# Turning the normed input, the keys and the normed head outputs by DMA in a hybrid decoder layer

## The edit

Three helpers on SyncE issue DMA transposes: `hTd` (`xn` to `hT`, tiles 4 to 15), `kTd` (`Kh` to `KhT`, one for each pair) and `onTd` (`on` to the new tile `onTb`, one for each tile, sample included). TensorE's turns of the same data and VectorE's evictions of them are gone; the input tiles 0 to 3, the sample's input and the sample's keys are still turned on TensorE. `Kh` and `KhT` become single buffers. Whoever waited for TensorE's turn now waits for the DMA. The lists of all five engines are put in a new order; the lists of the pairs 2 to 6 are shown.

```diff
+        onTb = sb("onTb", [128, 2, 512], BF16)
-        KhT = sbn(2, "KhT", [128, 512], BF16)
+        KhT = sb("KhT", [128, 8, 128], BF16)
 # tensor: feat, rows
-                w.wait_ge(v_hT, xo(TILES[r][1]) + 1)
+                if r < 2:
+                    w.wait_ge(v_hT, xo(TILES[r][1]) + 1)
+                else:
+                    w.wait_ge(d_hT[0], 16 * (r - 1))
+                    w.wait_ge(d_hT[1], 16 * (r - 1))
 # tensor: scores
-                take(TB)
-                w.wait_ge(g_Kh, r + 1)
-                kT_of(Kh[r % 2], t0, t_kT)
-                freed[TB] = (v_KhT, i + 1)
 # tensor: o_u
-                w.wait_ge(v_KhT, i + 1)
+                w.wait_ge(d_kT, 16 * (i // 2 + 1))
-                    mm = e.matmul(banks[UB][:, hs(h)], KhT[i % 2][:, hs(h)], Vt[i % 4][:, hs(h)], start=True, stop=True)
+                    mm = e.matmul(banks[UB][:, hs(h)], KhT[:, 2 * h + i % 2, :], Vt[i % 4][:, hs(h)], start=True, stop=True)
-            def onT(i):
...
 # tensor: pairs 2 to 6
-                o_turn(r), mix(s), F(r, 0), scores(a), F(r, 1), scores(b), o_u(a), state(r, 0), ZA(r, 0), onT(s), Q(r, 0), out(s, 0), out(s, 1)
-                mix(a), Q(r, 1), onT(a), state(r, 1), o_u(b), ZA(r, 1), ZB(r, 0), mix(b), out(a, 0), out(a, 1), ZB(r, 1), state(r, 2), U(r, 0)
-                onT(b), xT(n0), U(r, 1), state(r, 3), out(b, 0), V(c), V(d), out(b, 1), I(c), xT(n1), I(d)
+                o_turn(r), mix(s), F(r, 0), scores(a), F(r, 1), scores(b), o_u(a), state(r, 0), ZA(r, 0), Q(r, 0), mix(a), out(s, 0), out(s, 1)
+                Q(r, 1), o_u(b), state(r, 1), ZA(r, 1), ZB(r, 0), mix(b), out(a, 0), out(a, 1), ZB(r, 1), state(r, 2), U(r, 0), U(r, 1), out(b, 0)
+                V(c), state(r, 3), V(d), out(b, 1), I(c), I(d)
 # scalar: xsq
-                w.wait_ge(t_xT, x)
+                if i > 4 and i != SI:
+                    w.wait_ge(d_hT[(i - 1) % 2], 16 * ((i - 1) // 2 - 1))
+                else:
+                    w.wait_ge(t_xT, x)
 # scalar: pairs 2 to 6
-                osq(s), fsq(z), s0c(r, 0), s0c(r, 1), F(r, 0), fsc(z), F(r, 1), osq(a), oq(r, 0), ln(r), ZA(r, 0), fsq(s), s0c(r, 2), Q(r, 0)
-                oq(r, 1), Q(r, 1), xsq(n0), osq(b), s0c(r, 3), ZA(r, 1), ZB(r, 0), fsc(s), exps(r), ZB(r, 1), fsq(a), oq(r, 2), U(r, 0), oq(r, 3)
-                U(r, 1), fsc(a), gvv(c), xsq(n1), gvv(d), vh(c), vh(d)
+                s0c(r, 0), osq(s), fsq(z), F(r, 0), s0c(r, 1), fsc(z), F(r, 1), osq(a), oq(r, 0), ln(r), ZA(r, 0), fsq(s), s0c(r, 2), Q(r, 0)
+                Q(r, 1), oq(r, 1), osq(b), ZA(r, 1), xsq(n0), ZB(r, 0), fsc(s), exps(r), s0c(r, 3), ZB(r, 1), fsq(a), oq(r, 2), U(r, 0), fsc(a)
+                U(r, 1), oq(r, 3), xsq(n1), gvv(c), gvv(d), vh(c), vh(d)
 # vector: mixA
-                w.wait_ge(t_onT, y + 1)
+                w.wait_ge(d_onT[y % 2], 16 * (y // 2 + 1))
-                    op = e.scalar_tensor_tensor(mixT[y % 2][:, h, :], onT_ps[:, hs(h)], ghn[:, h:h + 1], z, ALU.mult, ALU.mult)
+                    op = e.scalar_tensor_tensor(mixT[y % 2][:, h, :], onTb[:, y % 2, hs(h)], ghn[:, h:h + 1], z, ALU.mult, ALU.mult)
 # sync: new
+            def hTd(i):
+                r, t0 = i // 2, 128 * (i % 2)
+                p = TILES[r - 2][1]
+                for full in (t_F, t_Q, t_ZA, t_ZB, t_U):
+                    w.wait_ge(full, p + 1)
+                w.wait_ge(t_V, xo(p) + 1)
+                w.wait_ge(t_I, xo(p) + 1)
+                w.wait_ge(g_xn, 3 * (xo(i) + 1))
+                e.dma_start_transpose(out=hT[r % 2][:, :, t0:t0 + 128], in_=xn[:]).then_inc(d_hT[i % 2], 16)
+            def kTd(r):
+                w.wait_ge(g_Kh, r + 1)
+                if r >= 1:
+                    w.wait_ge(t_u, TILES[r - 1][1] + 1)
+                e.dma_start_transpose(out=KhT[:], in_=f2(Kh[:])).then_inc(d_kT, 16)
+            def onTd(i):
+                y = yo(i)
+                w.wait_ge(v_on, y + 1)
...
+                e.dma_start_transpose(out=onTb[:, y % 2, :].rearrange("v (h t) -> v h t", h=4), in_=on[y % 2][:]).then_inc(d_onT[y % 2], 16)
 # sync: pairs 2 to 6
-                xl(n0), s0x(r, 0), xr(s), xr(a), xl(n1), st(z), xr(b), st(s), s0x(r, 1), s0x(r, 2), s0x(r, 3), st(a)
+                xr(s), xl(n0), onTd(s), xl(n1), onTd(a), s0x(r, 0), xr(a), st(z), st(s), s0x(r, 1), onTd(b), hTd(n0), xr(b), hTd(n1), s0x(r, 2)
+                kTd(r), s0x(r, 3), st(a)
```

More of the change, by code:

```diff
@@ L138, in build_nc @@
         Kt = sbn(2, "Kt", [128, 4, 256], BF16)
-        Kh = sbn(2, "Kh", [128, 4, 256], BF16)
+        Kh = sb("Kh", [128, 4, 256], BF16)
+        onTb = sb("onTb", [128, 2, 512], BF16)
         sza = sbn(2, "sza", [128, 4, 256], BF16)
@@ L204, in build_nc @@
                s0buf[2][:],
-               f32view(Qt[1], "p h t -> p (h t)"), f32view(Kt[1], "p h t -> p (h t)"), f32view(Kh[1], "p h t -> p (h t)"),
+               f32view(Qt[1], "p h t -> p (h t)"), f32view(Kt[1], "p h t -> p (h t)"), f32view(onTb, "p y t -> p (y t)"),
                f32view(sza[1], "p h t -> p (h t)"), f32view(gu[1], "p h t -> p (h t)"),
@@ L224, in build_nc @@
         a_xsq, g_xn, t_xT, v_hT = (sem(n) for n in ("a_xsq", "g_xn", "t_xT", "v_hT"))
+        d_hT = [sem("d_hT%d" % k) for k in range(2)]
+        d_kT = sem("d_kT")
+        d_onT = [sem("d_onT%d" % k) for k in range(2)]
         t_F, t_Q, t_ZA, t_ZB, t_U, t_V, t_I = (sem("t_" + n) for n in ("F", "Q", "ZA", "ZB", "U", "V", "I"))
@@ L235, in build_nc @@
             "v_kkS", "a_lnS", "v_scanS", "a_epS", "a_enS", "v_dcS", "g_QS", "g_KS", "g_KhS", "g_PmS"))
-        t_sc, v_sTm, t_kT, v_KhT, v_Spb, t_o, t_u, v_S = (sem(n) for n in ("t_sc", "v_sTm", "t_kT", "v_KhT", "v_Spb", "t_o", "t_u", "v_S"))
+        t_sc, v_sTm, v_Spb, t_o, t_u, v_S = (sem(n) for n in ("t_sc", "v_sTm", "v_Spb", "t_o", "t_u", "v_S"))
         a_osq, v_rso, g_rso, v_on, t_m, v_t1, g_P, g_mixB = (sem(n) for n in ("a_osq", "v_rso", "g_rso", "v_on", "t_m", "v_t1", "g_P", "g_mixB"))
-        t_onT, v_mixA, t_out, v_res, a_fsq, v_rsf, g_rsf, a_fsc, g_y = (sem(n) for n in (
-            "t_onT", "v_mixA", "t_out", "v_res", "a_fsq", "v_rsf", "g_rsf", "a_fsc", "g_y"))
+        v_mixA, t_out, v_res, a_fsq, v_rsf, g_rsf, a_fsc, g_y = (sem(n) for n in (
+            "v_mixA", "t_out", "v_res", "a_fsq", "v_rsf", "g_rsf", "a_fsc", "g_y"))
         t_scS, v_sTmS, t_kTS, v_KhTS, a_s0b, v_KhTm, t_q, a_oq, t_uq, v_snew, t_oT = (sem(n) for n in (
@@ L249, in build_nc @@
         kT_ps = banks[TB][:, 0:256].bitcast(BF16)
-        onT_ps = banks[TB][:, 256:512].bitcast(BF16)
         def following(r):
@@ L325, in rows @@
                 bk = proj_bank((g, i))
-                w.wait_ge(v_hT, xo(i) + 1)
+                if i < 4 or i == SI:
+                    w.wait_ge(v_hT, xo(i) + 1)
+                else:
+                    w.wait_ge(d_hT[i % 2], 16 * (i // 2 - 1))
                 weights_in(g)
@@ L489, in I @@
                 rows(G_I, i, t_I, v_I)
[L491 to L494, removed]
+            xT(0), xT(1), F(0, 0), F(0, 1), xT(SI), FS(), QS(), Q(0, 0), Q(0, 1), prepare(), ZA(0, 0), ZA(0, 1), ZAS(), ZB(0, 0), ZB(0, 1), ZBS()
@@ L495, in tensor @@
+            U(0, 0), US(), U(0, 1), V(0), scores_sample(), V(1), V(SI), I(0), xT(2), I(1), I(SI), xT(3), scores(0), F(1, 0), F(1, 1), scores(1)
+            state(1, 0), o_u(0), ZA(1, 0), Q(1, 0), mix(0), Q(1, 1), ZA(1, 1), o_u(1), state(1, 1), mix(1), ZB(1, 0), out(0, 0), out(0, 1), ZB(1, 1)
+            state(1, 2), U(1, 0), U(1, 1), out(1, 0), state(1, 3), out(1, 1), V(2), V(3), I(2), I(3)
             for r in range(2, NR - 1):
                 (a, b), (c, d), (n0, n1), s = TILES[r - 1], TILES[r], following(r), SI if r == SQ else None
-                o_turn(r), mix(s), F(r, 0), scores(a), F(r, 1), scores(b), o_u(a), state(r, 0), ZA(r, 0), onT(s), Q(r, 0), out(s, 0), out(s, 1)
@@ L498, in tensor @@
-                mix(a), Q(r, 1), onT(a), state(r, 1), o_u(b), ZA(r, 1), ZB(r, 0), mix(b), out(a, 0), out(a, 1), ZB(r, 1), state(r, 2), U(r, 0)
-                onT(b), xT(n0), U(r, 1), state(r, 3), out(b, 0), V(c), V(d), out(b, 1), I(c), xT(n1), I(d)
-            scores(12), F(7, 0), F(7, 1), scores(13), o_u(12), Q(7, 0), Q(7, 1), ZA(7, 0), mix(12), o_u(13), onT(12), ZA(7, 1), mix(13), ZB(7, 0)
-            out(12, 0), ZB(7, 1), out(12, 1), U(7, 0), onT(13), U(7, 1), out(13, 0), V(14), V(15), out(13, 1), I(14), I(15), scores(14), scores(15)
@@ L502, in tensor @@
-            o_u(14), mix(14), mix(15), onT(14), o_u(15), out(14, 0), out(14, 1), onT(15), out(15, 0), out(15, 1)
+                o_turn(r), mix(s), F(r, 0), scores(a), F(r, 1), scores(b), o_u(a), state(r, 0), ZA(r, 0), Q(r, 0), mix(a), out(s, 0), out(s, 1)
+                Q(r, 1), o_u(b), state(r, 1), ZA(r, 1), ZB(r, 0), mix(b), out(a, 0), out(a, 1), ZB(r, 1), state(r, 2), U(r, 0), U(r, 1), out(b, 0)
+                V(c), state(r, 3), V(d), out(b, 1), I(c), I(d)
```

(84 more changed lines are left out.)

## The computation

```python
h = rms_norm(x, norm_g)
q, f, i, z_a, u, v, z_b = split(h @ w_in)          # 7 groups of 512 columns
# group A: HGRN2 recurrence, 4 heads of 128
forget = lb + (1 - lb) * sigmoid(f);  k = 1 - forget
o_a = chunked_recurrence(silu(q), log(forget), k, i, s0)   # S_t = diag(f_t) S_{t-1} + k_t v_t^T, o_t = S_t^T q_t
o_a = rms_norm(o_a, hgrn_norm_g) * silu(z_a)
# group B: spatial gating over chunks of 128 rows
v_n = layer_norm(gelu(v))
o_b = gelu(u) * (W_causal @ v_n + b_s) * silu(z_b)
y = rms_norm(x + concat(o_a, o_b) @ w_out, final_norm_g)
# outputs: y of prompt and sample, the final states, the last chunk's v_n
```

## Where the time went without the edit

| what | value |
|---|---|
| median of 3 runs | 419.38 us (418.15 to 436.53) |
| profiled execution | 414.31 us, span of its slowest core 412.4 us |
| TensorE busy | 339.3 us (82%) |
| VectorE, ScalarE, GpSimd busy | 272.0, 270.9, 209.0 us (66%, 66%, 51%) |
| DMA | 57.63 MB, 43.7% of 16 engines' time |
| chain that ended last | TensorE 44%, ScalarE 13%, VectorE 11%, issue 11%, DMA 9%, GpSimd 6% |

### Profiler output for the unedited kernel

How to read it: one execution, slowest core, us unless ns; L and a number is a source line. 1 busy time by engine, 2 the same in 40 slices (tenths; PEclk the granted TensorE clock), 3 DMA queues, 4 the chain that set the end, 5 groups by cost and what they waited for, 6 DMA issues and landing times.

```text
span 412.4 us, 9150 instructions; the slowest of 8 cores (403.5 to 412.4 us)
## 1 busy us (share of the span) xinstructions
PE 339.3 (82%) x2880; PEld 240.2 (58%) x2880; DVE 272.0 (66%) x631; ACT 270.9 (66%) x525; POOL 209.0 (51%) x183
## 2 busy tenths in 40 slices
PE   0179949487789987998999899998999999997480
PEld 0068846156565765567756775675757757763430
DVE  0439263675956895479857985778478758956850
ACT  2439786735973768559775977488758865995232
POOL 2220070522487336564666466818973775476254
PEclk9999887799999989899999999999999999999686
DMA  7999999856332227230733072602151110500322
GB/s 190 326 254 288 213 351 286 242 199 173 126 103 84 98 49 257 79 130 28 255 104 129 27 255 72 238 0 105 52 206 56 48 52 3 197 8 1 129 77 102
DMA packets 36914, 57.63 MB, mean 140 GB/s; under 512 B 2946, under 2 KB 20226, under 8 KB 36868
## 3 DMA queue, kind: packets, MB, share of 16 engines
q1 hardware_dynamic: 36868, 57.05, 43.7%
HBM read 43.15 MB, written 13.89 MB: 138 GB/s over the span
## 4 chain that ended last, share of the span: by engine, by line
PE 44%; ACT 13%; issue 11%; DVE 11%; DMA 9%; POOL 6%; SPq 3%; POOLq 1%; DVEq 0%; ACTq 0%
PE bank L308 19%; PE bank L451 12%; PE bank L330 8%; DMA s0buf<-s 3%; SPq L1124 3%; DMA xres<-w_in 2%; DMA xin<-xs 2%; ACT xn L526 2%; POOL xn L1007 2%; DVE kk L763 2%; DVE xres L953 2%; ACT mixT L678 1%; DVE Spb L870 1%; ACT Tt L542 1%; ACT L542 1%
## 5 line engine op out<-in xcount | busy, mean ns | idle before, releaser
L308 PE MATMUL bank<-hT,w_in_sb 128*128 128x256 bf16 x1280 | 156.8, 281 | 10.1 <-DVE w_in_sb L740 5.2
L308 PEld LDWEIGHTS bank<-hT,w_in_sb 128*128 128x128 bf16 x1280 | 126.7, 101 | 31.8 <-issue 13.0
L330 PE MATMUL bank<-w_in_sb,hT 128*128 128x512 bf16 x272 | 64.1, 386 | 5.6 <-DVE w_in_sb L740 5.6
L451 PE MATMUL bank<-w_out_sb,mixT 128*128 128x512 bf16 x272 | 64.0, 384 | 4.0 <-POOL mixT L1108 1.9
L1074 POOL TENSOR_TENSOR rso<-rso,mhalf 128x4 f32<-128x4 f32 x17 | 21.9, 1287 | 69.7 <-DVE rso L907 69.7
L330 PEld LDWEIGHTS bank<-w_in_sb,hT 128*128 128x128 bf16 x272 | 26.6, 99 | 36.9 <-issue 7.7
L451 PEld LDWEIGHTS bank<-w_out_sb,mixT 128*128 128x128 bf16 x272 | 26.2, 99 | 33.5 <-issue 6.1
L1089 POOL TENSOR_TENSOR xres<-xres,gf_bc 128x1024 f32<-128x1024 f32 x17 | 40.0, 2352 | 9.7 <-ACT xres L685 9.6
L953 DVE TENSOR_TENSOR xres<-bank,xres 128x512 f32<-128x512 f32 x34 | 22.9, 688 | 30.7 <-PE bank L451 30.0
L1108 POOL TENSOR_TENSOR mixT<-t,gu 128x512 bf16<-128x512 bf16 x16 | 23.2, 1450 | 20.8 <-DVE t L927 20.8
L633 ACT ACTIVATE vhat<-gv,vrs 128x512 bf16<-128x512 f32 x16 | 13.0, 813 | 27.0 <-DVE vrs L823 27.0
(11 more groups left out here) (155 smaller groups left out, 692.5 us busy)
## 6 DMA issues: line engine op xcount, KB each, us to landing
xin<-xp SPq DMA_DIRECT2D x16, 512.0 KB, 5.9
xres<-xp SPq DMA_DIRECT2D x16, 512.0 KB, 5.0
yp<-xres SPq DMA_DIRECT2D x16, 512.0 KB, 3.0
xres<-w_in SPq DMA_DIRECT2D x20, 256.0 KB, 7.6
s0buf<-s SPq DMA_DIRECT2D x16, 256.0 KB, 3.1
ss_o<-s0buf SPq DMA_DIRECT2D x16, 256.0 KB, 2.3
mixT<-w_in SPq DMA_DIRECT2D x8, 256.0 KB, 7.6
s0buf<-w_in SPq DMA_DIRECT2D x5, 256.0 KB, 8.7
```

The costliest lines, as they stand in the source:

```text
L308: mm = e.matmul(banks[bk][:, bl * 256:(bl + 1) * 256], w_in_sb[:, c, col:col + 128], hT[r % 2][:, c, :], start=(c == 0), stop=(c == 7))
L330: mm = e.matmul(banks[bk][:], src[:, c, :], w_in_sb[:, c, 512 * g:512 * g + 512], start=(c == 0), stop=(c == 7))
L451: mm = e.matmul(banks[bk][:], mixT[yo(i) % 2][:, c, :], w_out_sb[:, c, 512 * hf:512 * hf + 512], start=(c == 0), stop=(c == 7))
```

## On the chip

Slower: a run takes 4.9% more time than it did.

The changed kernel takes 440.05 us (median of 4 runs, 435.44 to 441.0), the kernel before 418.76 us. The ratio is 1.0492, interval 1.0395 to 1.0589: slower.

A forecast was written before the change was run, and what follows sets the result against it. The prediction took TensorE, busy 90% or more of nearly every slice between about 95 and 385 us, as the bound. With 15 + 4 us saved and 15 to 17 lost to latency, it forecast 418 us, range 402 to 440.

The forecast's parts named there:

- not on the bound: The copies that VectorE loses were taken not to limit the kernel's time, so no gain was counted.
- the strongest way to slower: Transposes landing at 8.7 us like a loaded move, stalling four pairs by 5.7 us, two by about 2.5; near 435 us.
- chance of 0.34 for slower: Whole kernel: chance given to slower by over 2%; within 2% got 0.33, faster by over 2% 0.33.
- Latency of the input's turn: Input transposes in pairs still carrying sample states: landing put at 5 us, stalling 2 us in each of four, 8 us.
- the prediction's own formula: Input transposes of 256 KB: one landing L after its issue stalls the next pair by L - 3 us.
- Latency of the outputs' turn: Output turns: about 10 us of cover against an about equal chain, 4 to 6 us lost; last two uncovered, 3 us.
- The 4 us that the prediction saved on waits at the output turns: TensorE's waits at the output turns, 5.1 us, can go as well; counted as 4 us in the sum.
- TensorE's saving: Input, key and output turns leave TensorE: 8.2 + 6.3 + 6.7 = 21 us as upper bound, 15 us counted for overlap.
- savings of 19 and losses of 15 to 17: Whole kernel: 15 + 4 us saved on TensorE's turns and waits, 15 to 17 us lost to latency; within noise of no change.

## Afterwards

### Why the prediction was wrong

**The main cause.** The change made VectorE read both inputs of the gating from SBUF, where one had come from PSUM, and here such an instruction waited while GpSimd's long products ran. The gating went from a mean of 340 to 745 ns, the projection's wait for it from 1.8 to 27.9 us. With the DMA turn kept and the operand alone moved back to PSUM the kernel took 421.88 us, 1.0166 of before where the change is 1.0492: 3.3 of the 4.9%, some 13 us. The other way round, the kernel before with that operand alone moved to SBUF took 428.3 and 429.7 us in the runs that its ratio of 1.035 counts. The Trainium skill has this rule in "SBUF — State Buffer", section "Who interferes with whom": a Vector instruction with two SBUF inputs contends with a GpSimd instruction that reads SBUF, and the one that issues later blocks until the other ends. The trace agrees: four gatings of about 340 ns took 4.76 us beside two GpSimd products of 2.19 us each, and every one of the 17 slow gatings ended 0.15 us after a GpSimd operation, while the 47 others kept to 335 to 350 ns. With the operand in PSUM all of them did (332 to 352 ns), beside GpSimd too.

**What failed.** The prediction counted what VectorE loses (its copies, "not on the bound") and never asked what the DMA turn does to the operand of the instruction that reads the result. In this kernel the turn on TensorE left its result in a PSUM bank, the DMA turn in an SBUF tile. VectorE's part was thus put at nothing, and it cost 26.1 us of VectorE's time and some 13 us of the kernel's. This cost is nowhere in the sum, and none of its rivals named it; the strongest way to slower was a DMA turn that lands after 8.7 us, and the turns landed after 2.8 to 3.4 us in the median. Its chance of 0.34 for slower was no foresight of this cause.

**Latency of the input's turn: too high.** It was put at 5 us with 8 us of stalls, 2 us in each of four pairs, beyond some 3 us that other work covers. The turns landed after 3.3 us in the median. TensorE waited 0.3 us for them, and 3.6 us in the kernel with the outputs alone put back on TensorE, where the gating is not slow. By the prediction's own formula a landing of 3.3 us stalls some 0.3 us a pair, so the landing was the term that was too long.

**Latency of the outputs' turn: about right, by a chain not seen in full.** The prediction gave it 4 to 6 us in the pairs and 3 us at the end. With the outputs alone put back on TensorE the kernel took 413.36 us, 8.5 us less than with their DMA turn and a PSUM operand (0.997 against 1.0166; by the two intervals I estimate 3 to 13 us). That difference is net of the TensorE time that the DMA turn frees. The 4 us that the prediction saved on waits at the output turns came back in another place: with the PSUM operand TensorE still waited 13.9 us for the gating behind the DMA turn, where it was 1.8 us before. Part of the loss is SyncE's list: a turn was issued at 209.89 us, when the state store issued at 203.72 had landed. How much is the list and how much the landing was not separated.

**TensorE's saving: too high.** 15 us were counted for all three turns. Two runs with the same lists, with and without the DMA turns of input and keys, are 0.997 and 1.0078 of before: 1.1%, about 4.5 us with intervals that just miss each other, where these turns held 14.5 us of busy time by their groups. The bound on TensorE was read too strongly, as a busy share of 90% or more in nearly every slice: of the 28 slices between 92.8 and 381.5 us 19 are there, the others at 7 or 8 tenths. TensorE's line of the page before (busy tenths in 40 slices):

```profile
PE   0179949487789987998999899998999999997480
```

And the groups' busy time did not leave TensorE whole: from the kernel before to the one with the outputs alone put back its busy time fell by 5.0 us, from 339.3 to 334.3, and its idle time rose by 3.4 us, from 73.1 to 76.5. Which other engine then sets the pace is not shown. Loading the residual input earlier took a VectorE wait of 10.9 us away and brought nothing (1.0007, interval 0.9964 to 1.005).

**The new order** alone, all turns on TensorE, costs 0.8% (1.0078, interval 1.0032 to 1.0123); the prediction had nothing for it.

The steps multiply to the result by their definition: 1.0078 for the order, 0.989 for input and keys (with their single buffers), 1.020 for the outputs' latency, 1.032 for the gating's operand, 1.049. The forecast of 418 us rested on savings of 19 and losses of 15 to 17; the savings and the input's stalls were put too high, and the largest loss was missing.

### What to carry to other kernels

When a transpose moves from TensorE to DMA and its result with it from PSUM to SBUF, as here, look up every instruction that reads it. Where VectorE then has two SBUF inputs while GpSimd is busy half of the span, expect it to stand behind GpSimd's longest operations. Turns that nobody awaits soon (the keys: 3.4 us to land in the median, 1.1 us waited) suit the DMA; a turn in the middle of a dependency chain pays the landing and whatever its list issues and awaits before it. Take a removed group's busy time as a gain only in part: here 14.5 us of it took 5.0 us off TensorE's busy time, and some 4.5 us off the kernel's time against the same lists.

### What the runs showed of the hardware

A DMA transpose of 128x1024 bf16 took 3.3 to 3.4 us from issue to landing in the median, one of 128x512 2.8 us (2.3 to 6.4), and each held SyncE's queue for about 1.2 us; packets rose from 36914 to 67281, for 7.5 MB more.

The last two projections ran at a lower granted clock than before. After, in windows (us, TensorE busy, granted clock, DMA share, GB/s):

```profile
411.10:415.20 4.10, 1.86 (x16) 0.50 0.15 34
415.20:421.50 6.30, 6.20 (x16) 0.58 0.23 62
421.50:423.50 2.00, 0.00 (x0) 1.00 0.00 0
423.50:428.90 5.40, 5.30 (x16) 0.68 0.15 61
```

The same stretch before:

```profile
388.00:391.90 3.90, 2.58 (x21) 0.50 0.00 1
391.90:396.60 4.70, 4.70 (x21) 0.78 0.19 56
396.60:398.50 1.90, 0.15 (x3) 1.00 0.02 4
398.50:402.20 3.70, 3.61 (x16) 1.00 0.35 142
```

While TensorE waited for the turned output, busy 1.86 of 4.10 us, the granted clock was 0.50, the lower level of 1.2 GHz; the 16 matmuls that followed took 6.21 us, at 0.58, and the next 16 took 5.31 us, at 0.68, in the chain. Before, the clock ahead of them was 0.50 as well, with TensorE busy 2.58 of 3.90 us, but they took 4.52 us at 0.78 and 3.63 us at 1.00. This is 3.4 us at the end that no row of the added work holds. That the wait for the turn caused it is not shown: no run changed it alone. Over the whole kernel the 272 matmuls of the output projection hold TensorE 11.3 us longer (75.3 against 64.0 us); the mean granted clock of the profiled core is 0.917 after and 0.949 before.
